# Routed experts of a fused encoder layer: GpSimd makes the scatter's index ahead of the landing wait, and the first gather drops its wait for TensorE

## The diff under test

The `idx_out` add and the wait for its own end go in front of the wait for the last scatter's landing. TensorE's third drain goes; GpSimd itself raises `s_xg_read` once all slots are out of TensorE (`s_slots_out`), so that its first gather waits for nothing that TensorE does after that.

```diff
             pool.wait_ge(s_slots_out, NT)
+            pool.sem_inc(s_xg_read, 1)
             pool.memset(ysb[:, 0:D], 0.0).then_inc(s_small_done, 1)
...
-                pool.wait_ge(s_scattered, g * 16 + 16)
-                pool.sem_inc(s_paced, 1)
                 pool.tensor_tensor(idx_out[i][:, 0:1], tbl[:, bass.ds((pair * 2 + i) * 2, 1)],
                                    idx_zero[:, 0:1], ALU.add).then_inc(s_idx_s, 1)
                 pool.wait_ge(s_idx_s, g + 2)
+                pool.wait_ge(s_scattered, g * 16 + 16)
+                pool.sem_inc(s_paced, 1)
                 pool.wait_ge(s_y_ready, g + 1)
...
             pe.drain().then_inc(s_shared_done, 1)
             pe.drain().then_inc(s_y_full, 1)
-            pe.drain().then_inc(s_xg_read, 1)
             pe.wait_ge(s_gathered, 16)
             turn_x(*range(NK)).then_inc(s_xg_read, 1)
```

## The computation

```python
def expert_block(args):
    tok, gt, e = args
    xb = jnp.take(xt, tok, axis=0, mode="fill", fill_value=0)
    hb = jax.nn.silu(xb @ w_gate[e]) * (xb @ w_up[e])
    return (hb @ w_down[e]) * gt[:, None].astype(xb.dtype)

y = lax.map(expert_block, (buf_tok.reshape(n_blocks, MOE_BLOCK),
                           buf_gate.reshape(n_blocks, MOE_BLOCK), blk_e))
routed = jax.ops.segment_sum(y.reshape(cap, D), buf_tok, num_segments=n_tok)
shared = (jax.nn.silu(xt @ s_gate) * (xt @ s_up)) @ s_down
return (routed + shared).reshape(B, T, D)
```

## Where the time went without the edit

| | |
|---|---|
| median of three runs | 2472.2 us (2457.45 to 2476.32) |
| the profiled execution's own time | 2490.7 us |
| its span | 2489.0 us |
| mean granted TensorE clock | 0.943 of full speed |
| busy: PE, PEld, DVE, ACT, POOL | 91%, 68%, 61%, 40%, 21% |
| gathers (L590), first and last start | 1343.1 us, 2439.6 us |
| gather, from issue to landing, min / median / max | 2.2 / 6.7 / 11.0 us |
| `idx_out` add (L597), 104 of them | 96.0 us, mean 923 ns |
| scatter (L602), 104 of them | 185.7 us, mean 1786 ns |

### Profiler output for the unedited kernel

One profiled execution on the slowest core, in us unless ns is written; L12 is line 12 of the kernel. 1 busy time (PEld: TensorE's weight loads), 2 busy tenths in 40 slices (PEclk: granted clock), 3 DMA queues, 4 the chain that ended last, 5 costly groups with the idle time before them and its releaser, 6 DMA issues.

```text
span 2489.0 us, 36045 instructions
## 1 busy us (share of the span) xinstructions
PE 2262.7 (91%) x12408; PEld 1702.1 (68%) x12409; DVE 1522.0 (61%) x2157; ACT 987.0 (40%) x1420; POOL 523.8 (21%) x528
## 2 busy tenths in 40 slices
PE   6979999979999978999997999999999999999992
PEld 2634444566766743678655888888888888888882
DVE  1159999955465547533973676657556755646655
ACT  2241112222122122331223676556556755645643
POOL 0000000022122100000002343333434433333340
PEclk8999999978798769999998999999999999999996
DMA  7010000000000022230534898879878887878964
GB/s 259 1 68 0 34 34 34 1 1 1 1 1 1 1 85 102 102 135 5 203 144 145 284 313 286 278 225 336 241 225 286 280 289 229 279 206 252 304 162 159
DMA packets 121842, 372.83 MB, mean 150 GB/s; under 512 B 16435, under 2 KB 22702, under 8 KB 121774
## 3 DMA queue, kind: packets, MB, share of 16 engines
q1 hardware_dynamic: 90462, 279.09, 29.7%
q0 software_dynamic: 30160, 88.64, 16.9%
q10 hardware_dynamic: 1152, 4.19, 0.4%
HBM read 321.01 MB, written 71.83 MB: 158 GB/s over the span
## 4 chain that ended last, share of the span: by engine, by line
PE 74%; DMA 11%; DVE 6%; issue 3%; ACT 3%; POOL 2%; ACTq 1%; POOLq 0%; SPq 0%; DVEq 0%; PEldq 0%
PE psum L942 66%; DMA arena<-xn_tokens,idx_now 10%; PE psum L1389 4%; POOL arena L543 2%; DMA arena<-in_ada_w_dram 1%; PE psum L1099 1%; PE psum L1404 1%; DVE arena L1557 1%; PE psum L1249 1%; DVE m L1556 1%; DVE arena L1647 1%; ACT wh L618 0%; ACT arena L618 0%; DVE arena L1649 0%; ACT wh_d L618 0%
## 5 line engine op out<-in xcount | busy, mean ns | idle before, releaser
L942 PE MATMUL psum<-arena 128*128 128x128 f32 (+7 forms) x3600 | 926.2, 410 | 37.3 <-ACT arena L618 10.6
L942 PEld LDWEIGHTS psum<-arena 128*128 128x128 f32 (+3 forms) x3600 | 539.7, 193 | 410.2 <-issue 346.3
L618 ACT ACTIVATE arena<-psum 128x512 f32<-128x512 f32 (+4 forms) x367 | 239.5, 654 | 670.2 <-PE psum L942 444.8
L1913 DVE SCALAR_TENSOR_TENSOR arena<-arena,psum 128x128 f32<-128x128 f32 x204 | 70.4, 346 | 268.1 <-ACT arena L910 267.3
L1868 DVE TENSOR_TENSOR wl<-raw,wh 128x2048 fp32r<-128x2048 f32 x96 | 216.7, 2284 | 11.2 <-ACT wh L618 11.1
L602 POOL DMA_INDIRECT moe_sum<-arena,idx_out x104 | 185.7, 1786 | 148.0 <-ACT arena L618 72.3
L942 PE MATMUL psum<-wl,xT_high 128*128 128x256 f32 x1632 | 212.3, 283 | 0.0
L942 PEld LDWEIGHTS psum<-wl,xT_high 128*128 128x128 f32 x1632 | 203.2, 192 | 0.0
L597 POOL TENSOR_TENSOR idx_out<-arena,idx_zero 128x1 int32<-128x1 int32 x104 | 96.0, 923 | 419.6 <-DMA moe_sum<-arena,idx_out 419.6
L618 ACT ACTIVATE wh<-raw 128x2048 fp32r<-128x2048 f32 x96 | 180.2, 1915 | 0.0
L1556 DVE MAX8 m<-arena 128x8 f32<-128x384 f32 (+5 forms) x192 | 171.4, 893 | 5.3
(11 more groups left out here) (318 smaller groups left out, 2980.1 us busy)
## 6 DMA issues: line engine op xcount, KB each, us to landing
raw<-in_exp_w_gate_dram SPq DMA_DIRECT2D x64, 1024.0 KB, 7.4
raw<-in_exp_w_up_dram SPq DMA_DIRECT2D x64, 1024.0 KB, 9.5
raw<-in_exp_w_down_dram SPq DMA_DIRECT2D x64, 1024.0 KB, 13.3
arena<-in_ada_w_dram SPq DMA_DIRECT2D x12, 2048.0 KB, 8.0
arena<-in_w_in_dram SPq DMA_DIRECT2D x5, 2048.0 KB, 7.8
arena<-in_x_dram SPq DMA_DIRECT2D x16, 512.0 KB, 11.1
wo<-in_w_out_dram SPq DMA_DIRECT2D x2, 2048.0 KB, 11.3
x_rows<-arena SPq DMA_DIRECT2D x8, 512.0 KB, 12.6
```

Source lines behind the costliest of these rows:

```text
L618: return act.activation(out_, in_, ACT.Copy, **kw)
L942: return pe.matmul(out_, lhsT, rhs, start=first, stop=last)
L1913: stt(out=hme[:, k * P:(k + 1) * P], in0=sge[:, k * P:(k + 1) * P], scalar=tf[:, bass.ds((b0 + b) * 2 + 5, 1)], in1=bank(BGU[k])[:, P:2 * ...
```

## Expected

The prediction took TensorE to bound the routed part. From 2472.2 us it subtracted 5 us for the earlier first gather and 4 us for gathers queuing less, giving 2463 us, between 2449 and 2477.

## On the chip

Change in run time: -0.46%.

| | before | after |
|---|---|---|
| median of 20 runs each | 2477.2 us (2455.5 to 2498.8) | 2466.0 us (2447.7 to 2483.0) |
| ratio | | 0.9954, 95% interval 0.9934 to 0.9975 |
| span of the profiled execution | 2489.0 us | 2458.5 us |

The account below looks back on a forecast made before the run.

Parts of the forecast that it names:

- With the same landing time of some 8 us it turns them 5 us sooner.: Start of the routed part: first gather issued near 1338, landing time unchanged, so TensorE transposes its rows 5 us sooner.
- the whole loop starts 5 us earlier: Start of the routed loop: with weights already split, the earlier first transposes take 5 us off the end.
- Hardly any of it lies on the path: GpSimd between landing and next scatter: up to 70 x 1.0 us saved, mostly off the path because TensorE releases the gathers.
- The price per block: GpSimd between a landing and the next scatter: the add and the 0.84 us gap behind it leave some 70 to 98 blocks.
- What can come back is a gather that queues less behind a scatter issued sooner: TensorE's 24 later waits for gathers: at most 26.5 us could return through sooner scatters; 4 us was taken.
- The way to the other side: Sooner scatters run into weight loads and gathers, 24 waits grow 1 us each, giving about 2491 us; no separate chance given.

Follow-up runs that it names:

- the start alone: Kernel before with only TensorE's third drain removed and GpSimd raising the signal itself, index add still behind the landing wait: ratio 0.9988 (0.9958 to 1.0017).
- the index order alone: Kernel before with only the index add moved ahead of the landing wait, TensorE's third drain kept: ratio 0.9983 (0.9954 to 1.0012).

## Afterwards

### Why the prediction was right, and where its steps failed

The forecast was 9 us: 5 from the first gather and 4 from scatters that start sooner. The kernel became 11 us faster (ratio 0.9954, interval 0.9934 to 0.9975). The two parts measured in the traces are 4.4 us each, 9 of the 11 us; the interval, 6 to 16 us, holds them. The sum was right; both ways to it had a wrong step, and that the errors left the sum alone is luck.

**The main cause.** About half of the gain is the first gather. It no longer waits for TensorE's drain, starts 4.6 us sooner, and TensorE's second transposes come 4.3 to 4.4 us sooner (25.9 us after the first index add instead of 30.2; 25.8 with this part alone). The other half is the index add that left the way between a scatter's landing and the next scatter. Scatters start sooner, so fewer of TensorE's register loads between two experts start within 3.5 us of a scatter's start (27 instead of 43 of 127). Such a load takes 0.8 us on average; one that comes over 4.5 us behind takes 0.3. The loads' sum fell from 67.8 to 59.7 us and TensorE's stops between experts from 27.9 to 21.5. With this part alone the sum is 60.1 and the stops are 21.5; with the start alone they are 70.8 and 30.9. Over all five traces of the loop (three with the old order, two with the new) the stops are 8.3 us shorter with the new order, the waits for gathers 3.6 us longer, and the loop 4.4 us shorter.

**"With the same landing time of some 8 us it turns them 5 us sooner."** Wrong in between, right at the end. The first gather had taken 8.2 us because SyncE issues the weight loads of two experts at 1341.94, 1.1 us ahead of it. Issued sooner it lands in 4.2 us, and the first transposes come 8.6 us sooner, not 5. With those weight loads held back in the kernel before, the gather also took 4.2 us. The Trainium skill, "DMA: Bandwidth & Descriptors", section "SWDGE vs HWDGE vs iDMA", says that an SDMA engine takes the two kinds of queues in turn; the doubled landing time beside the loads agrees. But the weights still have to move: now the second gather meets them and takes 10.3 us, TensorE waits 6.73 us for it instead of 2.98, and 4.3 us go back. That "the whole loop starts 5 us earlier" came out at 4.4.

**"Hardly any of it lies on the path", since TensorE releases the gathers and not the scatter.** The price per block was about right: from a landing to the scatter that waits for it, 1.78 us on average became 0.89. The reason was read from one block and doesn't hold over the loop: in 57 of 102 blocks before, the scatter ahead of the gather ended after TensorE's last transpose (42 after; the ends on TensorE are modelled, so the counts are rough). Gathers that start less than 2.2 us before the end of an expert fell from 11 to 2 of 63. What held is the outcome, as most gathers were in time in either order: the waits for them stayed at 23.5 and 22.4 us.

**"What can come back is a gather that queues less behind a scatter issued sooner ... I take a sixth of it, 4 us."** This step failed, and that its size was met is luck. The waits for gathers didn't shrink: 23.5 us before, 22.4 after, 26.9 with the index order alone. With two more adds between a landing and the scatter, so that scatters start later, they fell to 9.9 us while the kernel became 12 us slower. The time was in a row that the prediction passed over, TensorE's "issue" in front of gate-up, 11.7 us before and 2.3 after (without the first gate-up), which is a part of the stops between experts. They are the reading of two registers from SBUF: reading both twice made the kernel 54 us slower and the stops 68 us longer, and where each is read once the stops follow the loads' sum, 38 to 41 us below it in all six traces.

**The way to the other side**, 24 waits that each grow by 1 us, didn't come. Scatters took longer to land (median 9.0 us, 8.3 before), but in the changed kernel TensorE's waits behind the second block did not grow. With the index order alone they grew by 3.3 us in all.

**What stays open.** What in a scatter slows a register load of another engine is not shown; the traces show the time since its start, much the same in every run, and later scatters gave more slow loads. Nor is it shown what slowed the first load of the changed kernel, 1.88 us ahead of any scatter. With both registers read twice in the changed kernel too, it took 2519.8 us beside the 2521.3 of the doubled kernel before, where the account by the loads had let 10 to 20 us be expected: the stops were 4.4 us shorter, and that didn't reach the loop in that trace. Each part alone was too small for the runs to resolve (0.9988, interval 0.9958 to 1.0017, and 0.9983, interval 0.9954 to 1.0012); their sizes rest on stretches of one trace each, which repeat within 1.5 us for the old order and differ by 2.4 us for the new one.

### What to carry to other kernels

An engine off the critical path can still stretch the short stops of the one on it: list the sequencer's register loads between stages with their durations, min beside median, and ask what was started some microseconds ahead of the slow ones. A transfer that is moved ahead of a burst lands faster than its old time, and the next transfer pays for the burst, so count the gain at the second block and not at the first. Where two profiled executions differ in a stage that the change doesn't touch (here 19.9 of 30.5 us), measure from the last event ahead of the change.

### What the runs showed of the hardware that was not expected

A register load by TensorE from SBUF takes 0.30 us undisturbed (296 to 299 ns at the least for the first load of an expert, in every run). Between 2 and 3.5 us behind the start of a scatter that adds 128 rows into HBM it takes 0.88 us on average before the change, 0.85 after and 1.01 with two more adds between a landing and the scatter, with single ones of 1.5 us; in the first 2 us behind that start it takes 0.32 us (35 loads). The Trainium skill, "DMA: Bandwidth & Descriptors", section "Latency and other measured facts", gives about 600 ns as the floor of such a load; the load's own row in these traces has half of that, and the measurement decides. With the register arithmetic and the assertion that this program puts behind each load, one read takes 0.64 us of TensorE's sequencer, and 126 more reads in the loop lengthened its stops by 68 us, 0.54 us each.

GpSimd's one-column add takes 0.19 us at the least, but its mean was 0.92 us before, where it came after a landing and often fell beside VectorE's subtractions of 2.28 us. Each of the 54 adds of 104 that took over 0.4 us ran beside one and ended within 0.1 us of a VectorE instruction's end; after the change 2 adds do. One of them:

```profile
1505.99 1.89 POOL L597 TENSOR_TENSOR idx_out<-arena,idx_zero 128x1 int32<-128x1 int32 x1 [4.96 <-DMA moe_sum<-arena,idx_out]
```

VectorE was in an instruction of 2.28 us from 1505.56, and the add ended with it, at 1507.88 against 1507.84. Moved directly behind the gather and the gather's own index add, its mean is 234 ns, as the groups of GpSimd's instructions after the change show (busy us, mean ns, idle before):

```profile
L596 POOL TENSOR_TENSOR idx_out<-arena,idx_zero 128x1 int32<-128x1 int32 x104 | 24.3, 234 | 0.0
```
